# Down products of a feed-forward stage by Strassen's method, with running sums in SBUF

## What was changed

In the nine middle pairs of each layer, the down products of token pieces 0 and 1 are formed by Strassen's method (Winograd's variant, seven products instead of eight): A11, A12, A21, A22 are quarters of the pair's two `w2` rows, S1 to S4 are sums of them made by GpSimd, and h1 to h4 are differences of h quarters made by VectorE, each split into high and low. Piece 2 stays plain. 36 groups replace the 24: 28 of three matmuls and 8 of six. Four products go to running sums in `o_col`, three to `sum1`, `sum6`, `sum7` in SBUF, which run over all nine pairs and are joined once, in the last pair. Weight blocks per middle pair go from 20 to 24. One subtraction on `o_col` ahead of the first middle pair is not shown; counts of semaphores and places in SBUF change with it. The scratch for descriptors of dynamic DMA is set to 2048 bytes.

```diff
+    h1_lo, h3_lo, h2_lo, h4_lo, h4_hi, h2_hi = (c.at(f"h_{n}{tag}", [P, TP], F32R, at)[:, :] for n, at in (
+        ("1_lo", 22528), ("3_lo", 23936), ("2_lo", 57088), ("4_lo", 43008), ("4_hi", 43008 + 4 * TP),
+        ("2_hi", 43008 + 8 * TP)))
+    h1_hi, h3_hi = h_hi[:, 0, piece(1)], h_lo[:, 0, piece(1)]
+    sum1, sum6, sum7 = (c.at(f"sum{n}_{tag}", [P, KC // 2, TP], F32, at) for n, at in ((1, 81664), (6, 87296), (7, 92928)))
...
+    RELEASES = {(0, 7): 3, (4, 3): 2, (5, 3): 1, (7, 3): 1, (6, 3): 1}
     PARTS = ("A11", "S2", "S1", "A12", "S3", "A22", "S4", "A21")
     PLACES = ((0, 2), (0, 0), (1, 1), (1, 0), (0, 1), (1, 2))
-    DOWN = (2, 3, 4, 5, 6, 7, 0, 1, 2, 3, 4, 5, 6, 7, 0, 1, 2, 3, 0, 1, 4, 5, 6, 7)
+    DPARTS = ("A11", "A12", "A21", "A22", "S4", "S1", "S3", "S2")
+    GROUPS = [(1, m) for m in range(4)] + [(2, m) for m in range(4)] + [(0, m) for m in range(KC)] + \
+        [(x, m) for x in (3, 4, 5, 7, 6) for m in range(4)]
+    DOWN = (2, 3, 4, 5, 6, 7, 0, 1) * 4 + (2, 3, 4, 5)
...
+        return 0 if i == 0 else 12 + 24 * (i - 1)
...
+        elif u in (D0, D1):
+            eng.wait_ge(s_wl, b_wu + first_block(i) + (19 if u == D0 else 20))
+            eng.wait_ge(s_sum, b_sum + 15 * i)
...
+        def down_low(i):
+            r0, r1 = raw_of(i, D0), raw_of(i, D1)
+            a11, a21, a12, a22 = raw_half(r0, 0), raw_half(r0, 1), raw_half(r1, 0), raw_half(r1, 1)
+            at = {part: first_block(i) + 16 + k for k, part in enumerate(DPARTS)}
+            s1, s2, s3, s4 = (block_sum(at[x]) for x in ("S1", "S2", "S3", "S4"))
+            sums = b_sum + 15 * (i - 1) + 10
+            low(at["A11"], a11)
+            low(at["A12"], a12)
+            low(at["A21"], a21)
+            low(at["A22"], a22)
+            block_free(g, at["S3"])
+            nc.gpsimd.tensor_tensor(s3, a11, a21, ALU.subtract).then_inc(s_sum, 1)
+            nc.gpsimd.tensor_tensor(s4, a12, a22, ALU.subtract).then_inc(s_sum, 1)
+            g.wait_ge(s_sum, sums + 2)
+            nc.gpsimd.tensor_tensor(s4, s4, s3, ALU.add).then_inc(s_sum, 1)
+            nc.gpsimd.tensor_tensor(s1, a21, a22, ALU.add).then_inc(s_sum, 1)
+            g.wait_ge(s_sum, sums + 4)
+            block_free(g, at["S2"])
+            nc.gpsimd.tensor_tensor(s2, s1, a11, ALU.subtract).then_inc(s_sum, 1)
+            low(at["S4"], s4)
+            low(at["S1"], s1)
+            low(at["S3"], s3)
+            low(at["S2"], s2)
...
-            for j in (0, 1):
-                unit_low(i, D0 + j, down_block(i, j))
+            down_low(i)
...
+        def terms(out, pairs):
+
+            last = len(pairs) - 1
+            for n, ((wh, wl), (xh, xl)) in enumerate(pairs):
+                for k, (w, x) in enumerate(((wh, xh), (wh, xl), (wl, xh))):
+                    mm = nc.tensor.matmul(out, w, x, start=(n == 0 and k == 0), stop=(n == last and k == 2))
+            return mm
...
         def downs(i):
-            down_ready(i)
             sums = b_v + 14 * (i - 1)
-            for t in range(PIECES):
-                pe.wait_ge(s_hl, b_hl + 3 + 6 * i + (4, 5, 6)[t])
-                for m in range(KC):
-                    n = KC * t + m
-                    b = DOWN[n]
-                    if n >= KC:
-                        pe.wait_ge(s_da, b_da + 24 + 24 * i + max(x for x in range(n) if DOWN[x] == b) + 1)
-                    elif b in (2, 3):
-                        pe.wait_ge(s_v, sums + (6, 7)[b - 2])
-                    elif b == 4:
-                        pe.wait_ge(s_si, b_si + 3 + 6 * i + 6)
-                    elif b in (5, 7, 0):
-                        pe.wait_ge(s_v, sums + {5: 9, 7: 13, 0: 14}[b])
-                    elif b == 6:
-                        pe.wait_ge(s_h, b_h + 3 + 6 * i + 1)
-                    else:
-                        pe.wait_ge(s_h, b_h + 3 + 6 * i + 6)
-                    down(i, t, m, at((6 + b) % 8, TP))
+            n0 = first_block(i) + 16
+            at_block = {part: n0 + k for k, part in enumerate(DPARTS)}
+            h = lambda j, t: (h_hi[:, j, piece(t)], h_lo[:, j, piece(t)])
+
+            def w(part, m):
+                hi, lo = block(at_block[part])
+                return hi[:, m, :], lo[:, m, :]
+
+            for g, (which, m) in enumerate(GROUPS):
+                b = DOWN[g]
+                if (which, m) == (1, 0):
+                    pe.wait_ge(s_wl, b_wu + n0 + 1)
+                    pe.wait_ge(s_hl, first_low(i) + 2)
+                elif (which, m) == (2, 0):
+                    pe.wait_ge(s_wl, b_wu + n0 + 2)
+                    pe.wait_ge(s_hl, first_low(i) + 4)
+                elif (which, m) == (0, 0):
+                    pe.wait_ge(s_wl, b_wu + n0 + 4)
+                    pe.wait_ge(s_hl, first_low(i) + 5)
+                elif m == 0:
+                    pe.wait_ge(s_wl, b_wu + n0 + {3: 5, 4: 5, 5: 6, 7: 7, 6: 8}[which])
+                    if which != 3:
+                        pe.wait_ge(s_hsl, b_hs + 4 * (i - 1) + {4: 1, 5: 2, 7: 3, 6: 4}[which])
+                if g >= 8:
+                    pe.wait_ge(s_da, first_add(i) + max(x for x in range(g) if DOWN[x] == b) + 1)
+                elif b in (2, 3):
+                    pe.wait_ge(s_v, sums + (6, 7)[b - 2])
+                elif b == 4:
+                    pe.wait_ge(s_si, b_si + 3 + 6 * i + 6)
+                elif b in (5, 7, 0):
+                    pe.wait_ge(s_v, sums + {5: 9, 7: 13, 0: 14}[b])
+                elif b == 6:
+                    pe.wait_ge(s_h, b_h + 3 + 6 * i + 1)
+                else:
+                    pe.wait_ge(s_h, b_h + 3 + 6 * i + 6)
+                o = at((6 + b) % 8, TP)
+                if which == 0 and m < 4:
+                    mm = terms(o, [(w("A11", m), h(0, 2)), (w("A12", m), h(1, 2))])
+                elif which == 0:
+                    mm = terms(o, [(w("A21", m - 4), h(0, 2)), (w("A22", m - 4), h(1, 2))])
+                else:
+                    part, x = {1: ("A11", h(0, 0)), 2: ("A12", h(1, 0)), 3: ("S4", h(1, 1)), 4: ("A22", (h4_hi, h4_lo)),
+                               5: ("S1", (h1_hi, h1_lo)), 6: ("S2", (h2_hi, h2_lo)), 7: ("S3", (h3_hi, h3_lo))}[which]
+                    mm = terms(o, [(w(part, m), x)])
+                if (which, m) in RELEASES:
+                    mm.then_inc(s_wu, RELEASES[which, m])
+                else:
+                    mm.then_inc(s_d, 1)
...
+        def high_h_sum(i, k, hi, total):
+
+            act.wait_ge(s_hs, b_hs + 4 * (i - 1) + 4)
+            nc.scalar.activation(hi, total, ACT.Copy).then_inc(s_hsh, 1)
...
-            high_weights(n + 15, n + 16, n + 17)
+            high_weights(n + 15, n + 16)
             high_h(i, 0, 1)
-            high_weights(n + 18, n + 19)
+            high_weights(n + 17, n + 18, n + 19)
             high_h(i, 2, 3)
-            high_weights(after)
-            high_h(i, 4, 5)
+            high_weights(n + 20)
+            high_h_sum(i, 0, h4_hi, gate[:, 0, piece(0)])
+            high_h_sum(i, 1, h1_hi, first[:, :])
+            high_h_sum(i, 2, h3_hi, second[:, :])
+            high_h_sum(i, 3, h2_hi, third[:, :])
+            high_h(i, 5)
+            high_weights(n + 21, n + 22, n + 23)
...
+        def h_sum(i, out, a, b, after):
+            if after:
+                v.wait_ge(s_hs, b_hs + 4 * (i - 1) + after)
+            nc.vector.tensor_tensor(out, a, b, ALU.subtract).then_inc(s_hs, 1)
+
+        def h_sum_low(i, k, hi, lo, total):
+            v.wait_ge(s_hsh, b_hs + 4 * (i - 1) + k)
+            nc.vector.tensor_tensor(lo, total, hi.bitcast(F32), ALU.subtract).then_inc(s_hsl, 1)
+
+        def h_sums(i):
+            g00, g01, g10, g11 = (gate[:, j, piece(t)] for j, t in ((0, 0), (0, 1), (1, 0), (1, 1)))
+            v.wait_ge(s_h, b_h + 3 + 6 * i + 5)
+            h_sum(i, first[:, :], g01, g00, 0)
+            h_sum(i, second[:, :], g11, g01, 0)
+            h_sum(i, third[:, :], g11, first[:, :], 1)
+            h_sum(i, g00, g10, third[:, :], 3)
+
+        def joined(out, a, b, after):
+            if after:
+                v.wait_ge(s_out_sum, b_out_sum + after)
+            nc.vector.tensor_tensor(out, a, b, ALU.add).then_inc(s_out_sum, 1)
...
+            h_sums(i)
             done(8)
             gated(i, 5, at((6 + 1) % 8, TP))
-            low_h(i, 4)
+            downs_added(i, range(2))
+            h_sum_low(i, 1, h4_hi, h4_lo, gate[:, 0, piece(0)])
             low_h(i, 5)
+            downs_added(i, range(2, 6))
+            h_sum_low(i, 2, h1_hi, h1_lo, first[:, :])
+            downs_added(i, range(6, 8))
+            h_sum_low(i, 3, h3_hi, h3_lo, second[:, :])
+            downs_added(i, range(8, 10))
+            h_sum_low(i, 4, h2_hi, h2_lo, third[:, :])
...
+        joined(sum6[:, :, :], sum6[:, :, :], sum1[:, :, :], 1)
+        joined(quarter_of(0, 0), quarter_of(0, 0), sum1[:, :, :], 0)
+        joined(sum7[:, :, :], sum7[:, :, :], sum6[:, :, :], 2)
+        joined(sum6[:, :, :], sum6[:, :, :], quarter_of(1, 1), 2)
```

(143 more changed lines are left out.)

2 lines of the change are left out of this document (1 added, 1 removed).

## What the kernel has to compute

```python
def channel_and_ple(x, p, w13, w2, w_ple, w_gate, g, b):
    gate, up = jnp.split(x @ w13, 2, axis=-1)
    ffn = (jax.nn.silu(gate) * up) @ w2
    ple = jax.nn.sigmoid(x @ w_gate) * (p @ w_ple)
    return layer_norm(ALPHA * x + ffn + ple, g, b)
```

## The kernel as it stood

| what | before |
|---|---|
| time, median of 3 runs (lowest to highest) | 3069.37 us (3065.58 to 3081.97) |
| profiled execution, its own time | 3085.32 us |
| its span in the profile | 3083.4 us |
| TensorE matmul (PE), busy | 2995.1 us, 97% |
| VectorE (DVE), busy | 1591.7 us, 52% |
| GpSimd (POOL), busy | 1145.5 us, 37% |
| ScalarE (ACT), busy | 1084.1 us, 35% |
| matmuls of `down` (L2418), share of the chain that ended last | 16% |
| matmuls of `part_product` (L2446), share of the same chain | 25% |

### Profiler output for the unedited kernel

The page is one execution under the profiler, slowest core; times in us unless marked ns, Lnnn a source line. Parts: engine busy times, 40 slices in busy tenths (PEclk is TensorE's granted clock), DMA queues, the critical chain, the costliest instruction groups (busy, mean ns, idle before and its releaser), DMA issues.

```text
span 3083.4 us, 47154 instructions
## 1 busy us (share of the span) xinstructions
PE 2995.1 (97%) x19065; PEld 2812.9 (91%) x19065; DVE 1591.7 (52%) x3177; ACT 1084.1 (35%) x2311; POOL 1145.5 (37%) x795
## 2 busy tenths in 40 slices
PE   8998999999999999999989999999999999999997
PEld 8697777888999999999988999987799999999997
DVE  1898665444453444333564555475445433344446
ACT  2575454443123222222224455454412222222221
POOL 3132100035336665666222221211542566665550
PEclk9998799999999999999999999999999999999999
DMA  3021000022111111111212111111211111211121
GB/s 104 21 63 49 1 1 1 8 69 74 52 35 43 61 48 42 49 49 58 80 58 66 45 51 42 47 43 62 71 49 41 42 51 46 62 49 42 48 76 57
DMA packets 209451, 150.85 MB, mean 49 GB/s; under 512 B 28914, under 2 KB 195764, under 8 KB 209236
## 3 DMA queue, kind: packets, MB, share of 16 engines
q1 hardware_dynamic: 209236, 147.85, 16.0%
HBM read 128.09 MB, written 19.73 MB: 48 GB/s over the span
## 4 chain that ended last, share of the span: by engine, by line
PE 89%; DVE 7%; issue 2%; ACT 1%; DMA 0%; PEld 0%; PEldq 0%; SPq 0%; POOL 0%; DVEq 0%; ACTq 0%; POOLq 0%
PE psum L2446 25%; PE psum L154 24%; PE psum L2418 16%; PE psum L1824 6%; PE psum L714 4%; PE psum L685 3%; PE psum L1396 2%; PE psum L1364 2%; DVE junk L947 2%; PE psum L696 2%; PE psum L1380 1%; PE psum L648 1%; DVE bias L906 1%; PE psum L1339 1%; PE psum L1797 0%
## 5 line engine op out<-in xcount | busy, mean ns | idle before, releaser
L154 PE MATMUL psum<-x_hi,w_hi 128*128 128x352 f32 (+1 forms) x1464 | 481.7, 329 | 10.0 <-POOL x_lo L1786 4.1
L154 PE MATMUL psum<-x_hi,w_lo 128*128 128x352 f32 (+1 forms) x1464 | 472.7, 323 | 0.0
L154 PE MATMUL psum<-x_lo,w_hi 128*128 128x352 f32 (+1 forms) x1464 | 472.0, 322 | 0.0
L2331 POOL TENSOR_TENSOR w_lo<-w_raw,w_hi 128x512 fp32r<-128x512 f32 x264 | 354.5, 1356 | 205.7 <-ACT w_hi L2672 205.7
L123 POOL TENSOR_TENSOR w_hi<-w_raw,zeros 128x1024 fp32r<-128x1024 f32 (+1 forms) x77 | 128.7, 1672 | 690.2 <-PE psum L154 484.0
L2446 PE MATMUL psum<-x_hi,w_hi 128*128 128x352 f32 x1152 | 371.5, 323 | 0.0
L2446 PE MATMUL psum<-x_lo,w_hi 128*128 128x352 f32 x1152 | 369.4, 321 | 0.0
L2446 PE MATMUL psum<-x_hi,w_lo 128*128 128x352 f32 x1152 | 369.1, 320 | 0.0
L2833 DVE TENSOR_TENSOR o_col<-psum,o_col 128x352 f32<-128x352 f32 x528 | 266.3, 521 | 170.8 <-PE psum L2418 170.2
L2418 PE MATMUL psum<-h_hi,w_hi 128*128 128x352 f32 x1056 | 341.3, 323 | 4.0 <-DVE o_col L2833 2.5
L2418 PE MATMUL psum<-h_lo,w_hi 128*128 128x352 f32 x1056 | 338.4, 320 | 0.0
(11 more groups left out here) (613 smaller groups left out, 6268.3 us busy)
## 6 DMA issues: line engine op xcount, KB each, us to landing
w_raw<-in_ffn_w_dram SPq DMA_DIRECT2D x132, 512.0 KB, 3.8
w_raw<-in_b_w_in_dram SPq DMA_DIRECT2D x24, 512.0 KB
w_raw<-in_ple_w_gate_dram SPq DMA_DIRECT2D x16, 512.0 KB
x_nat<-in_x_prompt_dram SPq DMA_DIRECT2D x8, 512.0 KB, 7.7
w_raw<-in_a_w_in_dram SPq DMA_DIRECT2D x8, 512.0 KB
w_raw<-in_a_w_in_dram SPq DMA_DIRECT2D x16, 256.0 KB
x_rows<-x_rows SPq DMA_DIRECT2D x8, 512.0 KB, 2.6
out_new_b_v_prompt_dram<-valsB SPq DMA_DIRECT2D x8, 512.0 KB, 3.3
```

The lines of the kernel that those rows point to most:

```text
L154: last = c.nc.tensor.matmul(out, w, x, start=(n == 0), stop=(n == 3 * len(terms) - 1))
L2331: nc.gpsimd.tensor_tensor(lo, src, hi.bitcast(F32), ALU.subtract).then_inc(s_wl, 1)
```

## On the chip

The edit cost 4.9% of the run time.

The changed kernel takes 3224.81 us (median of 4 runs, 3224.64 to 3225.14) against 3075.67 us for the kernel before on the same chip: 149 us more, ratio 1.0487, 95% interval 1.0456 to 1.0518.

The account below looks back on a forecast made before the run. The prediction took TensorE to bound the middle pairs; a 4.6 us wait less 1.9 us saved in each of 18 pairs made 49 us more, giving 3118 us, 8 times in 10 between 3062 and 3160.

Parts of the forecast that it names:

- 12 of 144 down matmuls less in a pair, 0.159 us each, 34 us in all: Down matmuls of the 18 middle pairs: 216 fewer in all save 34 us if TensorE stays fed, which was not expected.
- VectorE's work between SBUF tensors takes about three times as long beside GpSimd: Around the start of downs: VectorE instructions between SBUF tensors take about 0.5 us alone, 1.4 to 1.6 us while GpSimd runs.
- One low part, one product and four differences cost 6 to 8 us: VectorE around the start of downs, beside GpSimd's new sums: these instructions together take 6 to 8 us instead of 3.
- The last product 5 to 8 us into downs, the low part at 7.5 to 10.5: Last h quarter of a middle pair: its product comes 5 to 8 us into downs, its low part at 7.5 to 10.5.
- TensorE waits 4 to 6.5 us in a pair; 4.6 us taken, and no cost behind the wait: Ahead of piece 2 in downs: TensorE waits 4 to 6.5 us; with 4.6, 18 x (4.6 - 1.9) = 49 us more.
- The seven joins hide behind the last pair's products: Last pair of a layer: the seven joins of running sums run behind that pair's products, with no time added.
- VectorE's added adds fit, GpSimd has room: Middle pairs: VectorE's twelve further adds fit into the eight banks' slack, and GpSimd has room over a whole pair.

## Review

### Why the prediction failed on the size

**The main cause.** The kernel became 149 us slower because TensorE waits in each of the 18 middle pairs for the last product of gate and up, and for its low part, while VectorE makes the four h differences that the change put ahead of them; and those instructions, which read two SBUF tensors, take 1.5 to 1.6 us instead of 0.52 because GpSimd's new weight sums run at the same time. In one pair of the changed kernel TensorE waited 5.4 us and 1.2 us there, and then ran at half its clock for 5.0 us. Both halves are shown by runs. With the last product and its low part moved ahead of the differences, and no work taken out, the kernel took 3104.89 us; with the order kept and the GpSimd sums and their low parts cut to one column (their result left out), 3104.97 us; with both, 3070.92 us. The length of the feed-forward stage from its first middle pair on, in both layers and in one trace of each kernel, leaves out what happens ahead of it: 1222.3 us before, 1380.6 us changed, 1259.0 us with the order altered, 1244.3 us with GpSimd nearly silent, 1220.2 us with both. Of the 158 us lost there the order alone removes 122 and the silence alone 136, since the one matters through the other: GpSimd's hold costs TensorE little when nothing urgent stands behind it, and the order costs a wait of 1.5 us a pair when each difference takes 0.5 us.

**12 of 144 down matmuls less in a pair, 0.159 us each, 34 us in all: right.** With both edits, where TensorE hardly waited, 132 down matmuls took 21.18 us, against 22.9 us for 144 before.

**VectorE's work between SBUF tensors takes about three times as long beside GpSimd: right.** The differences took 1.48 to 1.58 us beside it; the fourth, after GpSimd had paused, 0.53 us; with GpSimd nearly silent all four took 0.51 to 0.53 us.

**One low part, one product and four differences cost 6 to 8 us: right, 7.5 us** (1080.64 to 1088.12).

**The last product 5 to 8 us into downs, the low part at 7.5 to 10.5: low, and here the forecast began to slip.** The product ended 8.7 us into downs and the low part 10.9. The forecast counted only the instructions from the last sum on. But GpSimd's first sum began when the second last part product ended, and stretched the product before that too (1.61 us where it took 0.51 before), so VectorE entered the stretch 1.9 us late: the PSUM sum ahead of the low part began with downs instead of 1.9 us before it. The forecast also named only the wait for the low part, ahead of the ninth group. TensorE stopped one group earlier, 3.3 us into downs, because the eighth group is written into the PSUM bank that the last product reads; with groups of six matmuls that came after 42 matmuls, 6.7 us into downs.

**TensorE waits 4 to 6.5 us in a pair; 4.6 us taken, and no cost behind the wait: the step that failed.** In one pair TensorE waited 6.6 us, and lost 8.9. The figure of 4.6 lay in the low half of its own range on the ground that the hold might be kinder, which no row showed. But even 6.5 us would have given 18 x (6.5 - 1.9) = 83 us more, about 3152 us. What the sum put at nothing is what an idle TensorE costs afterwards. After the wait of 5.4 us the granted clock was 0.50 (1.2 GHz) for the next 5.0 us, in which 12 matmuls took 1.9 us more than at 2.4 GHz; in the pair from 1109.84 it was 0.50 for 7.4 us, and that pair took 73.5 us. With the wait down to 1.5 us the granted clock stayed at 1.00. A pair so lost 7.7 us on the mean (64.87 to 72.57 us), not 2.7: 139 us in 18 pairs instead of 49. Of the 90 us between, the longer wait makes about 36 (18 x 2.0) and the half clock at least 34 (18 x 1.9); the rest is not taken apart.

**The seven joins hide behind the last pair's products: wrong by a smaller sum.** Joins are the additions that bring the running sums together at the layer's end. A layer takes 79.2 us longer, 9.9 us more than its nine pairs account for, some 20 us in two layers. Here is the chain at the end of layer 0 of the changed kernel:

```profile
1536.77 0.53 DVE o_col L3004
1537.30 1.53 DVE x_hi_plain L2970
1538.83 1.54 DVE x_lo_plain L2970
1540.40 1.62 DVE x_lo_plain L2970
1542.02 3.45 DVE o_col L3004 x8
...
1552.00 19.34 PE psum L154 x120
1571.34 2.44 issue
1573.78 9.52 PE psum L2473 x48
```

In the last middle pair the differences of x (`x_hi_plain`, `x_lo_plain`), which were there before, now stand between 36 adds instead of 24, and TensorE waits 3.9 us for banks; before, this pair was 42 and 22.9 us of TensorE without a gap. Then three joins (5.8 us from 1566.37) hold up the second product of the last pair, and TensorE waits 2.4 us. No run takes this apart; it is read from the chain. The extra shows in the kernel with both edits as well: there 35.4 us of the stage of layer 0 lie outside nine pairs of 63.66 us, and 39.6 us of that of layer 1 outside nine pairs of 63.58 us, against 27.3 us before. That gives back 20.4 of the 22.5 us that its 18 pairs save, which is why its two stages end 2.1 us shorter and not 34.

**VectorE's added adds fit, GpSimd has room: right** for the first eight middle pairs of a layer. In the kernel with both edits TensorE waited only 1.7 us in those of layer 0, and not for adds. With GpSimd's work whole and the order altered it waited 2.4 us there for adds, 0.3 us a pair. The scratch alone in the kernel before gave 0.9983.

### What to carry to other kernels

When a change gives a second engine work at a new moment, look at what the other engines do at that moment and not at its share of the span: GpSimd was at 43% over the call, yet it sat beside the one chain that TensorE waited for. Put what the next matmuls need ahead of what later ones need, even if that delays the later ones, and give instructions that read two SBUF tensors their price beside GpSimd (1.5 us here), not their price alone (0.5 us). Add to a wait of TensorE what the granted clock does after it, and check the last round of a loop by itself, where work from outside the loop is wedged in.

### What was not expected of the hardware

The costs of the two conditions did not add up: measured from a middle pair with both removed (63.66 us), the old order alone costs 1.3 us (64.92 us with GpSimd nearly silent), GpSimd's full work alone 1.9 us (65.54 us with the order altered), and the two together 8.9 us (72.57 us). Only together do they make, in these pairs, a wait after which the clock falls. In each of the 18 pairs of the changed kernel the granted clock was 0.50 after an idle stretch of 5.4 us; with GpSimd nearly silent it stayed at 1.00 after one of 1.5 us in each pair. At the end of layer 0 in the kernel with both edits it was 0.50 after a wait of only 2.1 us (1460.71 to 1462.80), so a shorter wait can do it too.
